# Sample stage of a hybrid decoder step: attention batches first, state heads between them, values by page, output weights split in the same stage

**Profiler page.** One profiled execution on the slowest core, in us unless ns is written; L12 is line 12 of the kernel. 1 busy time (PEld: TensorE's weight loads), 2 busy tenths in 40 slices (PEclk: granted clock), 3 DMA queues, 4 the chain that ended last, 5 costly groups with the idle time before them and its releaser, 6 DMA issues. The chain is left out here.

```text
span 1797.8 us, 25182 instructions
## 1 busy us (share of the span) xinstructions
PE 1609.2 (90%) x9156; PEld 1299.9 (72%) x9156; DVE 988.6 (55%) x2314; ACT 754.3 (42%) x1076; POOL 495.1 (28%) x637
## 2 busy tenths in 40 slices
PE   7799999997999999999999699999998378599998
PEld 5588888886877878788787466777776245377776
DVE  5322222254776676677666498888887341343332
ACT  4333333345445345444544466666666022221110
POOL 1323333333446545644654000000000210012121
PEclk9999999998999999999999699999999589899999
DMA  8433333453001101010110430100000845324342
GB/s 294 173 141 141 141 140 141 175 190 115 30 30 54 36 30 52 31 36 30 54 36 7 152 118 25 47 14 13 13 18 25 254 160 191 107 100 164 134 152 70
DMA packets 79827, 172.27 MB, mean 96 GB/s; under 512 B 9059, under 2 KB 15715, under 8 KB 79715
## 3 DMA queue, kind: packets, MB, share of 16 engines
q1 hardware_dynamic: 79714, 170.79, 27.7%
HBM read 114.13 MB, written 56.62 MB: 95 GB/s over the span
## 5 line engine op out<-in xcount | busy, mean ns | idle before, releaser
L92 PE MATMUL h_banks<-h_w_hi,h_x_hi 128*128 128x512 f32 x1088 | 435.1, 400 | 24.0 <-DVE h_x_lo L651 16.8
L94 PE MATMUL h_banks<-h_w_hi,h_x_lo 128*128 128x512 f32 x1088 | 426.6, 392 | 0.0
L93 PE MATMUL h_banks<-h_w_lo,h_x_hi 128*128 128x512 f32 x1088 | 426.3, 392 | 0.0
L92 PEld LDWEIGHTS h_banks<-h_w_hi,h_x_hi 128*128 128x128 f32 x1088 | 206.3, 190 | 66.6 <-DVE h_x_lo L651 17.2
L94 PEld LDWEIGHTS h_banks<-h_w_hi,h_x_lo 128*128 128x128 f32 x1088 | 205.8, 189 | 44.5
L93 PEld LDWEIGHTS h_banks<-h_w_lo,h_x_hi 128*128 128x128 f32 x1088 | 206.4, 190 | 40.6
L145 POOL TENSOR_TENSOR h_stage_or_levels<-h_stage_or_levels,h_qk_or_hgrn 128x128 f32<-128x128 f32 x192 | 107.4, 559 | 278.2 <-ACT h_stage_or_levels L589 278.2
L1078 ACT ACTIVATE p_scores<-p_scores,p_nmx 128x256 f32<-128x256 f32 (+15 forms) x128 | 153.1, 1196 | 6.2 <-DVE p_nmx L1129 5.9
L1214 PE MATMUL p_ops<-p_V,p_WT 128*128 128x128 f32 x1088 | 146.4, 280 | 8.8 <-ACT p_WT L1087 8.4
L1214 PEld LDWEIGHTS p_ops<-p_V,p_WT 128*128 128x128 f32 x1088 | 132.6, 193 | 15.8 <-ACT p_WT L1087 14.4
L1124 DVE CUSTOM_DVE_ANT_0 p_scores<-p_sps,p_zero 128x512 f32<-128x512 f32 x192 | 122.2, 686 | 15.9 <-PE p_sps L1188 15.7
(11 more groups left out here) (218 smaller groups left out, 2739.3 us busy)
## 6 DMA issues: line engine op xcount, KB each, us to landing
h_stage_or_levels<-in_w_in SPq DMA_DIRECT2D x32, 512.0 KB, 6.3
h_xs_sq_or_tok<-in_xT SPq DMA_DIRECT2D x17, 512.0 KB, 6.0
h_qk_or_hgrn<-in_x SPq DMA_DIRECT2D x17, 512.0 KB, 6.1
tmp_xh_s<-h_x_hi SPq DMA_DIRECT2D x17, 512.0 KB
tmp_xl_s<-h_x_lo SPq DMA_DIRECT2D x17, 512.0 KB
h_x_hi<-tmp_xh_s SPq DMA_DIRECT2D x17, 512.0 KB, 3.6
h_x_lo<-tmp_xl_s SPq DMA_DIRECT2D x17, 512.0 KB, 4.5
s_kc<-in_cache_k SPq DMA_DIRECT2D x32, 256.0 KB, 3.8
```

What stands on the lines that cost most here:

```text
L92: eng.matmul(out, x_hi[:, k, :], w_hi[:, k, :], start=(k == 0), stop=False)
L93: eng.matmul(out, x_hi[:, k, :], w_lo[:, k, :], start=False, stop=False)
L94: mm = eng.matmul(out, x_lo[:, k, :], w_hi[:, k, :], start=False, stop=(k == KD - 1))
```

**Old kernel.**

| what | us |
|---|---|
| time of the profiled execution | 1799.58 |
| its span | 1797.8 |
| TensorE busy / granted clock over the span | 1609.2 / 0.964 |
| first instruction of the sample stage | 1397.27 |
| issue of the state's load (2 MB), then the page table's issue took | 1402.38, 7.08 |
| first product of a state head | 1423.61 |
| one state head's rows on TensorE (1 + 8 products) | 0.40 + 1.95 |
| scaling of one head's state on VectorE | 1.22 |
| last part of attention ready | 1553.56 |
| first instruction of the output stage | 1557.12 |
| the split of `w_out` there, ScalarE / VectorE | 3.69 + 3.70 / 5.94 + 4.49 |
| first product with `w_out` | 1573.54 |

**Reference program.**

```python
# attention of the samples, for each batch and head
s = q @ k_all.T * 64 ** -0.5            # two maps, 512 cached keys + 8 new ones, masked
p = softmax(s)
o = (p[0] - lam * p[1]) @ v_all
# HGRN2 of the samples, for each batch and head (one chunk of 8 tokens)
b = cumsum(logf)
att[t, s] = sum_d q[t, d] * k[s, d] * exp(b[t] - b[s])      # s <= t
o = att @ v + (q * exp(b)) @ S
S_new = exp(b[-1]) * S + (k * exp(b[-1] - b)).T @ v
# both groups, prompt and samples
y = x + concat(norm(o_attn) * silu(g_a), norm(o_hgrn) * silu(g_h)) @ w_out
```

**Modification.** In the sample stage SyncE loads the page table and the batches' keys and values first, two slots instead of three (`AHEAD`), and each batch's pages still after the value products of the batch that had the slot. Attention of batch 0 starts without the state part. State head h is worked off inside batches h + 3 to h + 5, on TensorE between a batch's scores, its weight transposes and its values. The value products go page by page with the four heads inside. The state's own queries are a zeroed tile whose diagonal blocks are rewritten for each head, instead of a product with a mask. `w_out` is loaded in four pieces of 1 MB through a stage buffer and split in batches 2 to 5. Buffers of scores, keys and gains become single.

```diff
-        AHEAD = 3
+        AHEAD = 2
+        FIRST = 3
-        KT = sb("KT", [P, 2, H, PAST])
+        KT = sb("KT", [P, H, PAST])
+        w_stage = sb("w_stage", [P, 4, GW])
...
+            def cached(j):
+                b = j % AHEAD
                 if j >= AHEAD:
                     sp.wait_ge(s["kT_ps"], 4 * (j - AHEAD + 1))
                     sp.wait_ge(s["outs"], j - AHEAD + 1)
                 for g in range(NPG):
...
+            def load_w(n):
+                ks, cols = w_piece(n)
+                if n >= 1:
+                    sp.wait_ge(s["w_lo"], n)
+                load(w_stage[:, :, :], io["w_out"].rearrange("(k p) n -> p k n", p=P)[:, ks, cols], "w_load")
...
+            cached(0)
...
+            cached(1)
...
+            load(S[:, :, :, :].rearrange("p b h v -> p (b h) v"), io["state"].rearrange("b h d v -> d (b h) v"), "state_load")
+            for j in range(AHEAD, DEC_B):
+                cached(j)
+                if j < AHEAD + 4:
+                    load_w(j - AHEAD)
+                store_part(j - AHEAD)
...
# ScalarE
+            keys_out(0)
+            for j in range(DEC_B):
+                exp_row(j)
...
+                if j + 1 < DEC_B:
+                    keys_out(j + 1)
+                if AHEAD <= j < AHEAD + 4:
+                    w_rounded(j - AHEAD)
...
# VectorE
+            dve.wait_ge(s["state_load"], 16)
             for j in range(DEC_B + 1):
+                h = j - FIRST
+                if 1 <= j < DEC_B:
+                    row(j)
+                if 2 <= h < H + 2:
+                    decayed_state(h - 2)
+                    add_gains(h - 2, 0)
                 if j >= 1:
                     weights_out(j - 1)
+                if 0 <= h < H:
+                    level_rows(h)
+                    own_queries(h)
+                if 2 <= h < H + 2:
+                    add_gains(h - 2, 1)
+                if j >= 1:
                     out_part(j - 1)
+                if AHEAD <= j < AHEAD + 4:
+                    w_rest(j - AHEAD)
...
# TensorE
             def weight_columns(j):
                 pe.wait_ge(s["exp"], j + 1)
                 if j >= 1:
                     pe.wait_ge(s["pT"], 2 * j)
+                    pe.wait_ge(s["part"], j)
...
             def values(j):
...
-                for h in range(H):
-                    out = ops[32 * h:32 * h + 32, b, 0:DV]
-                    for g in range(NPG):
-                        pe.matmul(out, PT[:, b, g, 32 * h:32 * h + 32], vc[:, j % AHEAD, g, h * DV:(h + 1) * DV], start=(g == 0), stop=False)
-                    mm = pe.matmul(out, PT[0:DEC_T, b, NPG, 32 * h:32 * h + 32], v_new[:, j % AHEAD, h * DV:(h + 1) * DV],
+                for g in range(NPG):
+                    for h in range(H):
+                        pe.matmul(ops[32 * h:32 * h + 32, :], PT[:, b, g, 32 * h:32 * h + 32], vc[:, j % AHEAD, g, h * DV:(h + 1) * DV],
+                                  start=(g == 0), stop=False)
+                for h in range(H):
+                    mm = pe.matmul(ops[32 * h:32 * h + 32, :], PT[0:DEC_T, b, NPG, 32 * h:32 * h + 32], v_new[:, j % AHEAD, h * DV:(h + 1) * DV],
                                    start=False, stop=True)
                 mm.then_inc(s["outs"], 1)
...
             for j in range(DEC_B + 1):
+                h = j - FIRST
                 if j < DEC_B:
                     scores(j)
+                if h == 0:
+                    decayed_keys()
+                if 1 <= h < H + 1:
+                    state_rows(h - 1)
+                if 2 <= h < H + 2:
+                    gains(h - 2, 0)
                 if j >= 1:
                     weight_columns(j - 1)
+                if 0 <= h < H:
+                    level_products(h)
+                if 2 <= h < H + 2:
+                    gains(h - 2, 1)
+                if j >= 1:
                     values(j - 1)
                 if j + 1 < DEC_B:
                     key_columns(j + 1)
...
# pass_output
-            for n in range(4):
-                ks, cols = slice(n % 2 * 4, n % 2 * 4 + 4), slice(n // 2 * GW, n // 2 * GW + GW)
-                act.activation(w_hi[:, ks, cols], stage[:, n // 2, ks], ACT.Copy).then_inc(s["w_hi"], 1)
-                if n == 1:
-                    hi_parts(0, 0)
+            hi_parts(0, 0)
```

More of the change, by code:

```diff
@@ L1247, in ps @@
             return ctx.enter_context(nc.psum_tensor("s_" + name, shape, F32))
-        ident, nlam, w_out = keep[0], keep[2], keep[3]
+        ident, nlam, w_hi, w_lo = keep[0], keep[2], keep[3], keep[4]
         NK = PAST + DEC_T
-        AHEAD = 3
+        AHEAD = 2
+        FIRST = 3
         pages = sb("pages", [1, DEC_B * NPG], I32)
@@ L1271, in pass_samples @@
         part = sb("part", [P, 2, DV])
[L1272 to L1276, removed]
         levels = tuple((n, w) for n, w in enumerate(BLOCKS) if w <= DEC_T)
@@ L1298, in pass_samples @@
         eps = sb("eps", [P, 1])
-        lps, kps = pps
-        rps = ops[:, :, :].rearrange("p a (b v) -> p (a b) v", v=DV)
-        ups = [tps, [sps[b][:, :].rearrange("p (b v) -> p b v", v=DV) for b in range(2)]]
-        s = {n: sem(n) for n in ("pages", "new", "consts", "zero", "sign", "new_ps", "Q", "K_new", "kT_ps", "kT", "scores", "row_max",
[L1303 to L1307, removed]
+        tps = [ps(f"tps{n}", [P, 4, P]) for n in range(2)]
+        sps = ps("sps", [P, PAST])
+        pps = ps("pps", [P, 4, P])
+        nps = ps("nps", [P, DEC_T])
+        small = ps("small", [P, 2, P])
+        ops, pnew = small[:, 0, :], small[:, 1, :]
+        rps = ps("rps", [P, H, DV])
+        ups = ps("ups", [P, 4, DV])
+        lps = ups
+        s = {n: sem(n) for n in ("pages", "new", "consts", "zero", "sign", "new_ps", "Q", "K_new", "kT_ps", "kT", "scores", "row_max",
+                                 "neg_max", "exp", "recip", "coef", "pT_ps", "pT", "outs", "part",
+                                 "w_load", "w_hi", "w_lo",
+                                 "lf_load", "load", "state_load", "eps", "cumsum", "diff", "decay", "ebc", "level_operands", "leaf_q", "leaf_k",
+                                 "levels", "masked", "att", "kdT_ps", "kd_tok", "q_own", "v_own", "av", "gain_ps", "scaled", "state",
+                                 "o_sq", "o_ss", "o_root", "o_rs", "o_norm", "o_g", "o_out", "r_store")}
         s["kc"] = [sem(f"kc{p}") for p in range(AHEAD)]
@@ L1311, in pass_samples, with w_piece @@
         block = open_block(nc, ctx, s.values())
+        def w_piece(n):
+            return slice(n % 2 * 4, n % 2 * 4 + 4), slice(n // 2 * GW, n // 2 * GW + GW)
         @block.sync
         def _(sp):
[L1315 to L1324, removed]
@@ L1325, in _, with load @@
-            sp.dma_start(mask[:, :], io["new_mask"]).then_inc(s["consts"], 16)
-            sp.dma_start(is_map[:, :], io["is_map"]).then_inc(s["consts"], 16)
-            sp.wait_ge(s["pages"], 16)
[L1329 to L1342, removed]
+            def load(dst, src, done):
+                sp.dma_start(dst, src).then_inc(s[done], 16)
@@ L1343, in _ @@
+            load(pages[:, :], io["page_table"], "pages")
+            load(lfT[:, :], io["hl_s"], "lf_load")
+            load(go[:, :], io["run_go"], "lf_load")
+            load(qk_new[:, 0], io["q_s"][NP * P:NP * P + NS, :], "new")
+            load(qk_new[:, 1], io["k_s"], "new")
+            sp.wait_ge(s["pages"], 16)
+            def cached(j):
+                b = j % AHEAD
                 if j >= AHEAD:
@@ L1351, in _, with store_part, store_state @@
                 sp.dma_start(v_new[:, b], io["v_s"][j * DEC_T:(j + 1) * DEC_T, :]).then_inc(s["vc"][b], 16)
[L1352 to L1357, removed]
+            def store_part(j):
+                sp.wait_ge(s["part"], j + 1)
+                sp.dma_start(io["part_s"][j], part[:, j % 2]).then_inc(s["part_store"][j % 2], 16)
+            def load_w(n):
[3 more added lines that the diff above has]
+                load(w_stage[:, :, :], io["w_out"].rearrange("(k p) n -> p k n", p=P)[:, ks, cols], "w_load")
+            def store_state(h):
+                sp.wait_ge(s["state"], 2 * h + 2)
+                sp.dma_start(io["s_s"][:, h].rearrange("b d v -> d b v"), S[:, :, h]).then_inc(s["r_store"], 16)
+            cached(0)
+            load(mask[:, :], io["new_mask"], "consts")
+            load(is_map[:, :], io["is_map"], "consts")
+            load(qT[:, :], io["hq_s"], "load")
+            load(kT[:, :], io["hk_s"], "load")
+            cached(1)
+            load(v_tok[:, :], io["hv_s"], "load")
+            load(level[:, :, :], io["level_mask"][:, n0:n0 + 3], "load")
+            load(runs[:, :], io["runs"], "load")
+            load(gate[:, :], io["hg_s"], "load")
+            load(ng[:, :], io["hgrn_norm_g"].partition_broadcast(P).rearrange("p a b -> p (a b)"), "load")
+            load(S[:, :, :, :].rearrange("p b h v -> p (b h) v"), io["state"].rearrange("b h d v -> d (b h) v"), "state_load")
[4 more added lines that the diff above has]
```

(255 more changed lines are left out.)

65 lines of the change are left out of this document (18 added, 47 removed).

**Outcome.** Run time went up by 1.6%.

| | before | after |
|---|---|---|
| median of 4 runs, us | 1798.01 | 1825.23 (1823.62 to 1829.34) |
| ratio, 95% interval | | 1.0156 (1.0135 to 1.0178) |
| profiled execution / its span, us | 1799.58 / 1797.8 | 1824.99 / 1823.2 |
| granted clock over the span | 0.964 | 0.943 |
| stage starts | 1397.27 | 1396.20 |

The stage's first scores come 45.7 us earlier, and the batches take 72.2 us longer.

The account below looks back on a forecast made before the run. The sample stage's serial batch chain, with exposed key reloads, was taken to bound the kernel: output stage 18 us later, 4.5 us given back, +14 at full clock, plus 11 us for the lower clock: 1822 us, between 1802 and 1846.

Parts of the forecast that it names:

- The main cause: Key reloads with two slots: TensorE stands 9.6 us in each of six periods, 5.8 to issue plus 3.8 to land.
- The first scores: Start of the sample stage: with keys loaded first, scores start at 1414 instead of 1459.98, 46 us earlier.
- Value products with the heads in turn: Value products of each batch: the four column groups overlap, so values drop from 5.3 to about 1.8 us.
- The output stage: After the sample stage: without its split and with the gate at 1.3 instead of 3.19 us, gives back about 4.5 us.
- Batch 0 waited for the state's load: First batch of the sample stage: it waits for the state's load on VectorE, and its values end near 1436.
- six periods of 17.6: Batches with reloaded slots: each period is 9.6 wait + 3.2 to scores + 3.0 to values + 1.8 values.
- a last step of 3.4: End of the batch chain: 3.4 us added after the six periods.
- 22 for state work and the split: On the batch chain: state work and the w_out split add about 22 us in all.
- 11 for the lower clock: TensorE after idling: scores took 1.94 us against 1.06 warm; such pauses in every period add 11 us.
- The split within it: w_out split on the batch chain: the estimate on record had 3 us for each of four batches, 12 us.
- The other side: Batches: keys land well before 9.6 us or state work fits beside waits; period near 13 us, time 1785 us; faster 0.09.

**Why the prediction was right.**

The forecast was 1822 us, slower; measured were 1825.23 us.

**The main cause was named and sized.** The kernel keeps cached keys and values in two slots instead of three, and a slot is loaded again only when the value products of the batch that had it have ended. TensorE's next work is the key transposes that need this very load. I had 9.6 us of standing in each of six batches (last page issued 5.8 us after the values' end, landing 3.8 us later). The trace after shows six waits of 9.93, 9.81, 9.31, 9.07, 9.61 and 9.92 us, 57.7 us in all. Two slots alone, put into the kernel before, brought 58.4 us of such waits and the time from 1803.05 to 1872.94 us. With keys alone issued early enough, all else as after, no reload was waited for and the time was 1766.54 us, 59 us less than after (beside kernels before of 1800.06 and 1798.01 us).

**The gains were real, and together smaller than the losses.** The first scores come 45.7 us earlier (forecast 46). Value products with the heads in turn take 1.4 us a batch instead of 5.3 (forecast 1.8; 2.5 us at the lower clock), since the four heads lie on different groups of 32 columns: 32 instructions took 1.08 us, 8 of one head 1.06 us. That order alone in the kernel before gave a ratio of 0.9907. The Trainium skill, "TensorEngine Tiling (Array Packing)", section "Theoretical Speedup", gives up to 4x for a small dimension of at most 32; the 4 x 1.06 us against 1.08 us here agree with it. The output stage gave back 5.3 us (forecast 4.5): 2.5 us up to its first product, 2.8 us behind it. These gains come to about 85 us (46, then 34 for the values of eight batches, of which the first ran at the lower clock before, and 5). Against them stand about 111 us: 58 of waits, 10 in batch 0, 5 between the last values and the output stage, and by the estimates below 27 for state work and split inside the batches and 11 for the clock. The difference, 26 us, is what the spans show from the start of the sample stage to the end (427.0 instead of 400.5 us). The waits alone are smaller than the gains; they decide the sign because all the other losses together are smaller too: with the waits taken out and the rest left, the kernel took 0.9825 of the time before.

**Batch 0 waited for the state's load.** VectorE stood 6.6 us for it; the values of batch 0 ended at 1435.0 us (forecast 1436).

**The sum of the batches was right, two of its terms less so.** From the end of the first values to the end of the last I had 142 us (six periods of 17.6, a last step of 3.4, 22 for state work and the split, 11 for the lower clock); it took 143.9 us.

- Attention alone, with the waits taken off, was half a microsecond too long a batch: 7.5 us were measured where the value order alone was changed, and 8.0 were in the sum; the last step was 3.0 and not 3.4. That is 3.4 us too much in all.
- The lower clock was about right at 11 us. In the trace after, the way from the transposes to the scores is 4.46 us in four batches and 4.10 and 4.33 in two, where 3.18 stood before: 7.2 us. Slower value products, level products and state products that the next step waited for add about 4 us; this second figure is an estimate from the rows of three batches.
- State work and split were too low. What is left of the 143.9 us is 143.9 - 57.7 - 48 - 11 = 27 us and not 22 (48 is attention: six periods of 7.5 and a last step of 3.0). The kernel with keys two batches ahead fits this: 79.8 us for the same stretch, so 32 us beyond attention, of which about 5 were its own stretches at the lower clock. The 22 had been put down without a working. The split within it was 12, and moving the split into the pause shortened the stage by 6.2 us. How the state work divides among TensorE, VectorE and the waits between them was not measured by itself.

So the wait was forecast from rows and came as forecast; that the whole came within 4 us is in part luck, since 3.4 us too much for attention and about 5 too little for state work and split nearly cancel.

**The other side did not come.** The forecast gave a chance to 1785 us, if keys landed well before 9.6 us or state work were hidden beside the waits. The landing stayed at 3.6 us (median), and TensorE's program puts the state work between scores and values, while the pause lies behind the values: no instruction of TensorE ran in it.

**What to carry to other kernels.**

When a buffer is taken away to make room, ask what stands directly behind the release of the slot in the program of the engine that waits; if it is the first user of the reload, the whole way from issue to landing is exposed once in each round, and work moved into the loop hides none of it unless it stands in that gap. Operands freed at different times should be reloaded at their own times: here the keys' slot is free a full batch before the values', and splitting the one wait turned a ratio of 1.016 into 0.992, and putting the keys' reload ahead of the wait for the previous batch's values as well made it 0.983. When products of 32 columns go to different column groups, put the loop over groups inside.

**What was not expected.**

- SyncE's order counts beside its waits: pages of keys and values are issued in pairs 1.6 us apart, and keys issued merely behind the previous batch's values and piece of `w_out` still left 15.0 us of waits; ahead of them, none.
- The load of the state, 2 MB, holds up what SyncE issues behind it: with keys reloaded as soon as their transposes were done, four key loads behind it took 10.17 us to issue, 3.68 us elsewhere. The kernel before shows the same with the page table, 7.08 us for one issue. With keys issued two batches ahead eight issues behind it took 14.86 us, and no batch waited for them.
- With fast value products even three slots are just short: waits of 1.65 to 2.61 us at a batch of 7.5 us.
